# Decoder layer on eight cores: first loads and first norms in another order, gates by tanh

## The chip, the cores and the metric

The kernel runs on the 8 NeuronCores of one Trainium2 chip. Each core has its own engines: TensorE (PE, matmuls), VectorE (DVE), ScalarE (ACT), GpSimd (POOL) and SyncE (SP), and 16 DMA engines that carry the transfers which SP and POOL issue. The cores work on separate token rows and don't wait for each other. The metric is the device time in microseconds of the slowest core; of the kernel before, three runs gave 2766.44 to 2771.46, median 2768.69.

## The reference

One layer of a decoder (D = 1024, FFN width 2816) over a prompt group (2 x 8192 tokens) and a sample group (128 x 8 tokens with key/value caches), all with the same weights:

```python
h = x + 0.5 * SwiGLU_1(rms(x))
z = rms(h) @ W_in            # q_A k_A v_A | q_B k_B v_B | gate_A | gate_B
o_A = sliding-window attention (8 q heads / 2 kv heads, 129 keys, sinks)
o_B = 3 dilated groups x 4 heads over 4 kv heads, mixed by softmax denominators
h = h + (sigmoid(gate_A) * (o_A @ W_a) + sigmoid(gate_B) * (o_B @ W_b)) @ W_out
h = h + cross_attn(rms(h), mem_k, mem_v)      # 256 memory rows, 4 heads
h = h + 0.5 * SwiGLU_2(rms(h))
y = rms_final(h)
```

`mem_k` and `mem_v` of the prompt are `rms(mem) @ W_mem_k` and `rms(mem) @ W_mem_v`. The outputs are y and the new keys and values. The gates are (B, S, 1024) each, and `sigmoid(g) = (1 + tanh(g / 2)) / 2`.

## The kernel before

A core owns 2176 rows (17 tiles of 128) and recomputes the keys and values of 2048 rows ahead of them (its halo). Rows go in blocks of four tiles (five with the sample tile). A planner, `plan`, writes one list of steps (`self.steps`); each engine walks through the list and emits its own part of every step, so the position of a step in the list is its order on every engine and on both DMA queues. Semaphores tie the engines together, above all "bank full" and "bank free" of the eight PSUM banks, which the planner hands out in turn (`take`).

Stage 1 (`plan1`) does FFN 1 for eight blocks, the first of them four halo tiles. A block's FFN is 22 items (`plan_gu`): 16 matmuls of 128x512, tanh on ScalarE (`act_gu`, L1525), two multiplications on VectorE (L1672, L1678); then the down projection (`plan_dn`, L1334). Weights are jobs of up to 128 x 4096 in three slots. At their first use POOL reads them as f32 and casts them to bf16 in the transfer (`pool_ahead`, L1839); later uses come from a bf16 copy, `wscr`, over SP's queue. A w_gu job serves two items, and a job is issued when a step that needs the job three before has come up on POOL.

A norm of one tile has three steps. `na`: ScalarE squares the tile and sums (L1512), POOL makes the reciprocal root in two small operations (L1855, L1857). `nb`: VectorE scales the tile by it and by the gain vector into one of two buffers `u` (L1656). `nc`: TensorE transposes the result (8 matmuls of 128x128, L1300), ScalarE (odd norms) or VectorE (even ones) copies it out of PSUM (L1518, L1663). The square writes its useless elementwise result into the same `u` buffer, so it waits for the transpose of the norm two before.

The program's start: SP issues rope table, sinks, two gain vectors (broadcast to 128 partitions), four tiles `xh`, two memory tiles `xm`, then waits. POOL issues identity and masks and then reaches the `na` steps of six norms, four of the first block and two of the memory (`plan_memory`), ahead of the first `gu` step with its weight jobs. TensorE waits for identity and masks ahead of everything, VectorE for rope and sinks.

Stage 2 is the sample attention, stage 3 (`plan3`) the rest. The gates are computed there: `ga` for chunk 0 (`act_ga`, L2559), `gh` (`act_gh`, L2548 to L2551) for chunks 1 to 3, placed between 16 dilated attention units of dilation 16, and their sigmoids are stored to DRAM (`sgd`). A unit is S (scores on TensorE, row maximum on VectorE, L1773, exp on ScalarE, L1612), T (transpose of the probabilities, copy L1790) and V (L1489); the store of its result to `ob_d` is issued by POOL. Every second iteration there has also a norm of a tile of a later chunk. The sigmoids multiply the branch products in `dve_br` (L2651, L2653), and `dve_rows` (L2670) adds the output projection to the residual. Each change of ScalarE's function table is an instruction of its own, ACT_TABLE_LOAD, which the compiler puts ahead of the operation that needs it.

## Time and profile before

| | |
|---|---|
| median of three runs | 2768.69 us |
| profiled execution | 2769.4 us |
| its span, slowest core (core 7) | 2767.9 us |
| the other cores | 2736.0 to 2766.6 us |
| PE busy | 2334.1 us (84%) |
| DVE busy | 1209.6 us (44%) |
| ACT busy | 918.8 us (33%) |
| POOL busy | 391.5 us (14%) |
| mean granted TensorE clock, core 7 | 0.940 |

The profile is of one execution on the slowest core. Busy times overlap; a busy TensorE is not TensorE at its peak, since matmuls are pipelined. The share that an engine is busy says little of what a change there is worth: the timeline, with the idle time before a row and what ended it, tells that. In such a row "[8.95 <-DMA arena<-w_gu]" means that the engine stood 8.95 us and that a w_gu transfer released it. `arena` is the one tensor of on-chip memory in which all buffers lie, `ps` the PSUM banks. Queue q0 is POOL's, q1 SP's. The clock is the TensorE clock that was granted, as a share of full speed.

### The profile page before, as it was taken

Reading aid. Unit: us, or ns where it says so; the run is one execution under the profiler, and the core shown is the slowest. Engines: PE = TensorE matmul, PEld = TensorE weight load, DVE = VectorE, ACT = ScalarE, POOL = GpSimd, SP = SyncE. Lnnn points to the kernel's source line nnn. Section 1 sums busy time; section 2 is a strip of 40 time slices with the busy share of each in tenths; the row PEclk is TensorE's granted clock in tenths of the full one; section 3 lists DMA queues with packets and bytes.
Section 4 is the critical chain, followed back from the end, with each engine's and each line's share of the span. In section 5 each row is a group of like instructions: output and inputs, shape, how many; then the busy total and the mean of one; then the engine's idle time right before and its main releaser. Section 6 shows DMA issues by size and latency. Waiting matters only on the chain.

```text
span 2767.9 us, 44606 instructions; the slowest of 8 cores (2736.0 to 2767.9 us)
## 1 busy us (share of the span) xinstructions
PE 2334.1 (84%) x13976; PEld 1162.5 (42%) x13976; DVE 1209.6 (44%) x2452; ACT 918.8 (33%) x2194; POOL 391.5 (14%) x815
## 2 busy tenths in 40 slices
PE   3999797899999999988888867776788789788996
PEld 1445343444444444444544433343343344344553
DVE  2334143454555554544543333424442643744442
ACT  1122121344453353444444377342031122123220
POOL 1010110111111111123343112111000000000100
PEclk9999899899999999999999987888899899898998
DMA  6999997555455535357698863659568634543432
GB/s 144 175 162 215 220 246 175 183 171 168 164 170 172 190 126 181 126 141 185 143 171 178 197 194 117 172 149 223 169 152 185 219 129 150 201 175 113 162 122 92
DMA packets 108818, 465.60 MB, mean 168 GB/s; under 512 B 21456, under 2 KB 34384, under 8 KB 73136
## 3 DMA queue, kind: packets, MB, share of 16 engines
q1 hardware_dynamic: 68192, 317.60, 34.3%
q0 software_dynamic: 40400, 145.15, 28.1%
q8 instruction: 122, 2.00, 0.3%
q14 instruction: 104, 0.85, 0.1%
HBM read 470.30 MB, written 102.31 MB: 207 GB/s over the span
## 4 chain that ended last, share of the span: by engine, by line
PE 55%; DMA 19%; ACT 8%; issue 7%; DVE 6%; SPq 2%; POOL 2%; DVEq 0%; ACTq 0%; POOLq 0%
PE ps L1314 20%; PE ps L1334 14%; DMA arena<-w_gu 5%; PE ps L1350 4%; DMA wscr<-arena 4%; ACT arena L1612 3%; PE ps L2476 2%; PE ps L2433 2%; DMA arena<-w_d 2%; DMA o_kv<-arena 2%; DMA arena<-wscr 1%; DVE arena L1773 1%; PE ps L1300 1%; SPq L2755 1%; DMA arena<-cdk 1%
## 5 line engine op out<-in xcount | busy, mean ns | idle before, releaser
L1314 PE MATMUL ps<-arena 128*128 128x512 bf16 x4224 | 973.9, 387 | 87.0 <-DMA arena<-w_gu 50.6
L1314 PEld LDWEIGHTS ps<-arena 128*128 128x128 bf16 x4224 | 412.0, 100 | 571.4 <-issue 134.0
L1334 PE MATMUL ps<-arena 128*128 128x512 bf16 x2200 | 494.6, 384 | 16.2 <-DMA arena<-w_d 16.1
L1672 DVE SCALAR_TENSOR_TENSOR arena<-arena,ps 128x512 f32<-128x512 f32 x264 | 181.3, 687 | 477.6 <-ACT arena L1525 477.6
L1525 ACT ACTIVATE arena<-ps 128x512 f32<-128x512 f32 x264 | 158.2, 599 | 529.7 <-PE ps L1314 519.2
L1334 PEld LDWEIGHTS ps<-arena 128*128 128x128 bf16 x2200 | 214.6, 99 | 272.6 <-issue 31.9
L1656 DVE SCALAR_TENSOR_TENSOR arena<-arena 128x1024 bf16<-128x1024 f32 (+1 forms) x136 | 173.7, 1281 | 233.3 <-POOL arena L1857 232.8
L1612 ACT ACTIVATE arena<-ps,arena 128x256 bf16<-128x256 f32 x384 | 176.7, 473 | 207.8 <-DVE arena L1773 207.6
L1678 DVE TENSOR_TENSOR arena<-ps,arena 128x512 bf16<-128x512 f32 x264 | 182.1, 690 | 67.0 <-PE ps L1314 57.5
L1512 ACT ACTIVATE arena<-arena 128x1024 bf16<-128x1024 f32 x136 | 143.1, 1053 | 177.1 <-DVE arena L2670 61.3
L1855 POOL TENSOR_SCALAR arena<-arena 128x1 f32<-128x1 f32 x136 | 27.0, 199 | 1061.3 <-ACT arena L1512 1053.1
L1350 PE MATMUL ps<-arena 128*128 128x512 bf16 (+1 forms) x680 | 165.1, 393 | 1.3 <-DMA arena<-w_in 1.1
L1773 DVE TENSOR_REDUCE arena<-ps 128x2 f32<-128x512 f32 x192 | 122.7, 683 | 64.2 <-PE ps L1434 44.7
L1518 ACT ACTIVATE arena<-ps 128x1024 bf16<-128x1024 bf16 x59 | 60.4, 1024 | 224.2 <-PE ps L1300 224.1
L1300 PE MATMUL ps<-arena 128*128 128x128 bf16 x952 | 75.7, 228 | 66.6 <-DVE arena L1656 66.6
L1690 DVE SCALAR_TENSOR_TENSOR arena<-ps,arena 128x512 f32<-128x512 f32 x100 | 68.1, 689 | 99.2 <-PE ps L1334 98.5
L2433 PE MATMUL ps<-arena 128*128 128x512 bf16 x384 | 102.6, 423 | 8.7 <-ACT arena L1612 6.6
L2476 PE MATMUL ps<-arena 128*128 128x512 bf16 x408 | 96.9, 399 | 11.8 <-DMA arena<-w_out 6.1
L1300 PEld LDWEIGHTS ps<-arena 128*128 128x128 bf16 x952 | 64.2, 102 | 90.9 <-issue 72.6
L1663 DVE COPY arena<-ps 128x1024 bf16<-128x1024 bf16 x60 | 41.2, 686 | 131.6 <-PE ps L1300 131.5
L1350 PEld LDWEIGHTS ps<-arena 128*128 128x128 bf16 x680 | 65.5, 101 | 72.3 <-issue 11.5
L1857 POOL TENSOR_TENSOR arena<-arena 128x1 f32<-128x1 f32 x136 | 86.5, 636 | 20.3 <-POOL arena L1855 0.9
(216 smaller groups left out, 2324.8 us busy)
## 6 DMA issues: line engine op xcount, KB each, us to landing
arena<-wscr SPq DMA_DIRECT2D x171, 1024.0 KB, 5.7
wscr<-arena SPq DMA_DIRECT2D x42, 1024.0 KB, 11.8
arena<-w_gu POOLq DMA_DIRECT2D x33, 1024.0 KB, 14.0
arena<-hs SPq DMA_DIRECT2D x30, 512.0 KB, 16.2
arena<-wscr SPq DMA_DIRECT2D x18, 768.0 KB, 5.1
arena<-w_d POOLq DMA_DIRECT2D x12, 1024.0 KB, 12.7
arena<-xo SPq DMA_DIRECT2D x17, 512.0 KB, 13.7
hs<-arena POOLq DMA_DIRECT2D x17, 512.0 KB, 11.2
```

The costliest lines, as they stand in the source:

```text
L1300: ins = e.transpose(out=self.psb(f)[:, k * 128:(k + 1) * 128], in_=u[:, k * 128:(k + 1) * 128], identity=self.identb)
L1314: ins = e.matmul(self.ps[f.i][:, 0:512], lhsT=wv[:, w, k, col], rhs=self.uT1[:, k, 0:512], start=(k == 0), stop=(k == 7))
L1334: ins = e.matmul(self.ps[f.i][:, :], lhsT=self.hT[:, s.f0 + k, x * 128:(x + 1) * 128], rhs=wv[:, k, :], start=(s.part == 0 and k == 0), st ...
L1350: ins = e.matmul(self.ps[f.i][:, 0:nw], lhsT=self.uTm[:, k, n.col:n.col + 128], rhs=wv[:, k, :], start=(k == 0), stop=(k == 7))
L1525: e.activation(out=t[:, 0:512], in_=self.ps[s.g.i][:, :], func=AF.Tanh, scale=0.5).then_inc(self.free[s.g.i], 1)
L1612: ins = e.activation(out=P[:, h * 256:(h + 1) * 256], in_=self.ps[f.i][:, (h % 2) * 256:(h % 2) * 256 + 256], func=AF.Exp, bias=ost[:, k, ...
L1656: e.scalar_tensor_tensor(out=self.x[n.t.slot] if n.gain == GFINAL else self.u[n.i % 2], in0=self.x[n.t.slot], scalar=self.rs[:, n.i % 8:n. ...
L1672: e.scalar_tensor_tensor(out=t[:, 0:512], in0=t[:, 0:512], scalar=1.0, in1=self.ps[g.i][:, :], op0=ALU.add, op1=ALU.mult).then_inc(self.fr ...
L1678: e.tensor_tensor(out=self.hT[:, s.f, 0:512], in0=self.ps[u.i][:, :], in1=t[:, 0:512], op=ALU.mult).then_inc(self.free[u.i], 1)
L1773: e.tensor_reduce(out=out, in_=self.ps[f.i][:, :].rearrange("p (h k) -> p h k", h=2), axis=AX.X, op=ALU.max, negate=True).then_inc(self.s_ ...
L2433: ins = e.matmul(self.ps[f.i][:, :], lhsT=wv[:, s.w, k, col], rhs=b.uTp[:, k, 0:512], start=(k == 0), stop=(k == 7))
L2476: ins = e.matmul(self.ps[f.i][:, :], lhsT=act[:, k, x * 128:(x + 1) * 128], rhs=wv[:, k, :], start=(k == 0), stop=(k == s.kc - 1))
```

## The change

It has three parts.

1. The order of the first loads. `xh` is issued first on SP's queue, then the first gain, then rope, sinks, the memory gain and `xm`. On POOL's queue the identity is followed by the first three w_gu jobs, and the masks come after them. Each wait for these constants moves to their first use.
2. The first norms. The six first norms are "early": their squares write into `junk`, six buffers in memory that is free then, and don't wait for a transpose; the wait moves to the scaling. Both copies of norms 0 to 3 are ScalarE's. The memory norms' steps move into the first block's FFN items: square and scaling behind items 3 and 5 (f = 2 and 4), transposes behind items 5 and 7.
3. The gates. ScalarE makes `tanh(g / 2)`; VectorE multiplies by `(1 + tanh)`, which is twice the sigmoid; the factor 0.5 goes into the residual add of the output projection.

```diff
+        self.junk = [self.arena[:, self.o_K16 // 2 + i * 1024:self.o_K16 // 2 + i * 1024 + 1024] for i in range(6)]
...
     def plan_na(self, n):
         n.i = len(self.norms)
+        n.early = n.i < 6
+        if n.i >= 2 and self.norms[n.i - 2].uT is not None and not n.early:
+            self.plan_nc(self.norms[n.i - 2])
...
-        n.ev = "act" if n.i % 2 else "dve"
+        n.ev = "act" if n.i % 2 or n.i < 4 else "dve"
...
-    def plan_memory(self):
+    def plan_memory(self, f):
...
+        if f in (2, 4):
+            x = f // 2 - 1
...
             self.plan_na(n)
             self.plan_nb(n)
...
+        if f in (4, 6):
+            self.plan_nc(self.memn[f // 2 - 2])
+        if f == 6:
+            self.plan_gain(1, GMIX, [(self.s_u, self.memn[1].i + 1)])
...
         self.plan_load(bl[0])
+        self.step("const").at = 0
+        self.step("const").at = 1
         for n in self.norm1(bl[0]):
             self.plan_na(n)
+        for n in bl[0].n1:
             self.plan_nb(n)
             self.plan_nc(n)
-        self.plan_memory()
...
-        e.activation(out=self.u[n.i % 2], in_=self.x[n.t.slot], func=AF.Square, ...)
+        e.activation(out=self.junk[n.i] if n.early else self.u[n.i % 2], in_=self.x[n.t.slot], func=AF.Square, ...)
...
         e.wait_ge(self.s_rstd, n.i + 1)
+        if n.early and n.i >= 2:
+            self.filled(e, self.before(n))
...
         e.dma_start(out=self.identb, in_=self.ident_d[:, :]).then_inc(self.s_c[0], 16)
+        e.memset(self.mhalf, -0.5).then_inc(self.s_const, 1)
+        self.pool_at = 0
+        self.pool_ahead(e, self.pl.jobs[0])
         e.dma_start(out=self.masks, in_=self.masks_d[:, :, :]).then_inc(self.s_c[1], 16)
...
-            e.activation(out=g[:, s.w * tb:s.w * tb + 512], in_=self.ps[f.i][:, :], func=AF.Sigmoid).then_inc(self.free[f.i], 1)
+            e.activation(out=g[:, s.w * tb:s.w * tb + 512], in_=self.ps[f.i][:, :], func=AF.Tanh, scale=0.5).then_inc(self.free[f.i], 1)
...
-        e.tensor_tensor(out=self.m[:, s.j, 0:n], in0=self.ps[s.a.i][:, :], in1=ga[:, 0:n], op=ALU.mult).then_inc(self.free[s.a.i], 1)
+        e.scalar_tensor_tensor(out=self.m[:, s.j, 0:n], in0=ga[:, 0:n], scalar=1.0, in1=self.ps[s.a.i][:, :], op0=ALU.add, op1=ALU.mult).then_inc(self.free[s.a.i], 1)
...
-            e.tensor_tensor(out=x[:, c], in0=self.ps[f.i][:, :], in1=x[:, c], op=ALU.add).then_inc(self.free[f.i], 1)
+            if s.name == "out":
+                e.scalar_tensor_tensor(out=x[:, c], in0=self.ps[f.i][:, :], scalar=0.5, in1=x[:, c], op0=ALU.mult, op1=ALU.add).then_inc(self.free[f.i], 1)
+            else:
+                e.tensor_tensor(out=x[:, c], in0=self.ps[f.i][:, :], in1=x[:, c], op=ALU.add).then_inc(self.free[f.i], 1)
```

What this does to the order, at the program's start. In the rows below a line number is that of the kernel whose row it is, and "x4" means four such instructions in a row. First SP's queue, before:

```order
L1929 DMA arena<-rope 128x792
L1930 DMA arena<-sink 128x16
L1932 DMA arena<-gains 128x1024 x2
L1957 DMA arena<-xh 128x1024 x4
L1957 DMA arena<-xm 128x1024 x2
L2724 DMA arena<-gains 128x1024
L1957 DMA arena<-xo 128x1024 x5
```

and now:

```order
L1979 DMA arena<-xh 128x1024 x4
L1954 DMA arena<-gains 128x1024
L1951 DMA arena<-rope 128x792
L1952 DMA arena<-sink 128x16
L1954 DMA arena<-gains 128x1024
L1979 DMA arena<-xm 128x1024 x2
L2749 DMA arena<-gains 128x1024
L1979 DMA arena<-xo 128x1024 x5
```

The four tiles (`xh`) and the first gain have moved ahead of rope and sinks; the memory tiles (`xm`) are now last of the first loads.

POOL from its first transfer on, before (L1855 and L1857 are the two operations of a norm; six such pairs stand ahead of the weights):

```order
L1822 DMA arena<-ident 128x128
L1823 DMA arena<-masks 128x2048
L1824 MEMSET arena 128x8
L1855 TENSOR_SCALAR arena<-arena 128x1
L1857 TENSOR_TENSOR arena<-arena 128x1
L1855 TENSOR_SCALAR arena<-arena 128x1
...
L1857 TENSOR_TENSOR arena<-arena 128x1
L1839 DMA arena<-w_gu 128x4096 x11
L1839 DMA arena<-w_d 128x4096 x2
```

and now (L1876 and L1878 are that pair):

```order
L1842 DMA arena<-ident 128x128
L1843 MEMSET arena 128x8
L1860 DMA arena<-w_gu 128x4096 x3
L1846 DMA arena<-masks 128x2048
L1876 TENSOR_SCALAR arena<-arena 128x1
L1878 TENSOR_TENSOR arena<-arena 128x1
...
L1878 TENSOR_TENSOR arena<-arena 128x1
L1860 DMA arena<-w_gu 128x4096
L1876 TENSOR_SCALAR arena<-arena 128x1
L1878 TENSOR_TENSOR arena<-arena 128x1
L1860 DMA arena<-w_gu 128x4096
```

Three weight jobs stand ahead of the masks and of all norms, and the two pairs of the memory norms (the last two) stand between single weight jobs.

ScalarE's first instructions with their waits, before (L1512 square, L1518 copy out of PSUM, L1525 tanh of an FFN item):

```order
L1512 ACTIVATE arena<-arena 128x1024 [waits x_loaded0]
L1512 ACTIVATE arena<-arena 128x1024 [waits x_loaded1]
L1518 ACTIVATE arena<-ps 128x8x128 [waits bank_full1]
L1512 ACTIVATE arena<-arena 128x1024 [waits x_loaded2,bank_full0]
L1512 ACTIVATE arena<-arena 128x1024 [waits x_loaded3,bank_full1]
L1518 ACTIVATE arena<-ps 128x8x128 [waits bank_full3]
L1512 ACTIVATE arena<-arena 128x1024 [waits x_loaded4,bank_full2]
L1512 ACTIVATE arena<-arena 128x1024 [waits x_loaded5,bank_full3]
L1518 ACTIVATE arena<-ps 128x8x128 [waits bank_full5]
L1525 ACTIVATE arena<-ps 128x512 [waits bank_full6]
```

and now (L1529 square, L1535 copy, L1542 tanh):

```order
L1529 ACTIVATE arena<-arena 128x1024 [waits x_loaded0]
L1529 ACTIVATE arena<-arena 128x1024 [waits x_loaded1]
L1529 ACTIVATE arena<-arena 128x1024 [waits x_loaded2]
L1529 ACTIVATE arena<-arena 128x1024 [waits x_loaded3]
L1535 ACTIVATE arena<-ps 128x8x128 [waits bank_full0]
...
L1535 ACTIVATE arena<-ps 128x8x128 [waits bank_full3]
L1542 ACTIVATE arena<-ps 128x512 [waits bank_full4]
...
L1542 ACTIVATE arena<-ps 128x512 [waits bank_free5,bank_full0]
L1529 ACTIVATE arena<-arena 128x1024 [waits x_loaded4]
L1542 ACTIVATE arena<-ps 128x512 [waits bank_free7,bank_full2]
...
L1529 ACTIVATE arena<-arena 128x1024 [waits x_loaded5]
...
L1535 ACTIVATE arena<-ps 128x8x128 [waits bank_full3]
```

The four squares stand together and wait for their tiles alone, the four copies follow, and the squares of the two memory tiles (x_loaded4 and x_loaded5) stand between the tanhs of the FFN items. The order of stage 3 is as it was.

## Rows read from the trace of the kernel before

**Rows 1.** The timeline, all engines, 0 to 140 us: start, duration, engine, line [idle before].
```profile
2.91 5.05 SPq L1957 DMA_DIRECT2D arena<-xh  x4
...
17.71 1.28 ACT L1512 ACT_TABLE_LOAD   x1 [17.71 <-DMA arena<-xh]
...
33.52 1.27 DVE L1656 SCALAR_TENSOR_TENSOR arena<-arena 128x1024 bf16<-128x1024 f32 x1
...
34.94 1.01 PE L1300 MATMUL ps<-arena 128*128 128x128 bf16 x8 [2.14 <-DVE arena L1656]
...
36.05 1.02 ACT L1518 ACTIVATE arena<-ps 128x1024 bf16<-128x1024 bf16 x1 [5.87 <-PE ps L1300]
...
40.98 1.67 POOL L1839 DMA_DIRECT2D arena<-w_gu  x3
...
52.59 15.30 PE L1314 MATMUL ps<-arena 128*128 128x512 bf16 x64 [8.95 <-DMA arena<-w_gu]
...
134.95 5.34 PE L1334 MATMUL ps<-arena 128*128 128x512 bf16 x24
```

**Rows 2.** TensorE's waits in 52 to 135 us: total us, times, longest.
```profile
PE ps L1314 <- DMA arena<-w_gu: 13.2, 6, 9.0
```

**Rows 3.** DMA queues in 16:18, 44:46, 52:54 us: packets, MB, share of 16 engines.
```profile
q1 hardware_dynamic: 203, 0.75, 100.0%
...
q0 software_dynamic: 38, 0.31, 90.3%
...
q0 software_dynamic: 39, 0.32, 90.7%
...
q1 hardware_dynamic: 38, 0.16, 20.4%
```

**Rows 4.** Groups by line, ScalarE, whole run: count, busy us, mean ns, idle before.
```profile
L1612 ACT ACT_TABLE_LOAD x18 | 23.1, 1283 | 25.7 <-DVE arena L1773 25.6
...
L2548 ACT ACT_TABLE_LOAD x18 | 23.1, 1283 | 3.5 <-PE ps L2433 3.2
```

**Rows 5.** The chain of waits in 1590 to 1930 us, shares by line.
```profile
by line: PE ps L2433 17.4%; issue 10.9%; SPq L2755 7.3%; ACT arena L1612 5.8%; PE ps L2453 4.4%; DMA arena<-w_gu 4.2%; ACT L1612 4.2%; DMA arena<-w_out 3.6%; DMA wscr<-arena 3.3%; PE ps L2476 2.7%; ACT L2548 2.4%; DMA ob_d<-arena 2.2%; DMA 
```

**Rows 6.** The timeline, one pair of attention units with a norm.
```profile
1659.68 1.28 ACT L1612 ACT_TABLE_LOAD   x1 [3.65 <-DVE arena L1773]
...
1661.05 0.58 PE L1489 MATMUL ps<-arena 128*128 128x64 bf16 x8 [5.93 <-DVE arena L1790]
...
1663.79 3.19 PE L2433 MATMUL ps<-arena 128*128 128x512 bf16 x8
...
1664.22 0.60 ACT L2548 ACTIVATE arena<-ps 128x512 bf16<-128x512 f32 x1
...
1664.84 1.28 ACT L1612 ACT_TABLE_LOAD   x1
...
1670.78 1.06 ACT L1512 ACTIVATE arena<-arena 128x1024 bf16<-128x1024 f32 x1
...
1675.88 1.28 ACT L1612 ACT_TABLE_LOAD   x1 [3.96 <-DVE arena L1773]
```

**Rows 7.** The timeline, three rows near table loads, 1600 to 1860 us.
```profile
1607.64 1.29 DVE L1773 TENSOR_REDUCE arena<-ps 128x2 f32<-128x512 f32 x2 [3.03 <-PE ps L1434]
...
1613.85 3.57 PE L2433 MATMUL ps<-arena 128*128 128x512 bf16 x8 [5.75 <-ACT arena L1612]
...
1859.64 0.61 PE L1482 MATMUL ps<-arena 128*128 128x128 bf16 x8 [1.87 <-ACT arena L1629]
```

**Rows 8.** Two stretches: length, PE, PEld, DVE, ACT, POOL busy, clock, DMA share, GB/s.
```profile
1450.00:1560.00 110.00, 101.85 (x622) 53.12 (x619) 38.23 (x78) 41.30 (x92) 29.45 (x64) 0.98 0.77 174
...
1600.00:1725.00 125.00, 80.81 (x557) 39.13 (x556) 43.73 (x71) 93.29 (x197) 19.95 (x38) 0.80 0.50 165
```

**Rows 9.** Groups by line, VectorE, whole run.
```profile
L1672 DVE SCALAR_TENSOR_TENSOR arena<-arena,ps 128x512 f32<-128x512 f32 x264 | 181.3, 687 | 477.6 <-ACT arena L1525 477.6
...
L2670 DVE TENSOR_TENSOR arena<-ps,arena 128x512 f32<-128x512 f32 x68 | 47.0, 691 | 66.6 <-PE ps L2476 66.4
```

More of the change, by code:

```diff
@@ L391, in plan_na, with plan_nb, before @@
         n.i = len(self.norms)
+        n.early = n.i < 6
+        if n.i >= 2 and self.norms[n.i - 2].uT is not None and not n.early:
+            self.plan_nc(self.norms[n.i - 2])
+        self.norms.append(n)
+        self.step("na").n = n
+    def plan_nb(self, n):
         if n.i >= 2 and self.norms[n.i - 2].uT is not None:
             self.plan_nc(self.norms[n.i - 2])
-        self.norms.append(n)
-        n.old = self.norms[n.i - 2].tr if n.i >= 2 else None
-        self.step("na").n = n
-    def plan_nb(self, n):
         self.step("nb").n = n
+    def before(self, n):
+        return self.norms[n.i - 2].tr if n.i >= 2 else None
     def plan_nc(self, n):
@@ L645, in sample_slot @@
             self.slot_sample()
-    def plan_memory(self):
-        self.memn = []
-        for x in range(2):
-            t = Rec()
-            t.src, t.row = self.xm, 128 * x
-            t.slot, t.after = self.xfree.pop(0)
-            t.nload = self.pl.nth(("x", t.slot))
-            self.step("ld").t = t
+    def plan_memory(self, f):
+        if f == 0:
+            self.memn, self.memt = [], []
+            for x in range(2):
+                t = Rec()
+                t.src, t.row = self.xm, 128 * x
+                t.slot, t.after = self.xfree.pop(0)
+                t.nload = self.pl.nth(("x", t.slot))
+                self.step("ld").t = t
+                self.memt.append(t)
+        if f in (2, 4):
+            x = f // 2 - 1
+            t = self.memt[x]
             n = self.new_norm(t, GMEMKV, self.MU, 128 * x, [(self.s_x[t.slot], 16 * t.nload)])
@@ L1505, in act_na @@
             e.wait_ge(*w)
-        if n.old:
-            self.filled(e, n.old)
-        elif n.i >= 2:
-            e.wait_ge(self.s_u, n.i - 1)
+        if not n.early:
+            if self.before(n):
+                self.filled(e, self.before(n))
+            else:
+                e.wait_ge(self.s_u, n.i - 1)
         if n.i >= 8:
             e.wait_ge(self.s_ve, n.i - 7)
-        e.activation(out=self.u[n.i % 2], in_=self.x[n.t.slot], func=AF.Square, accum_out=self.ss[:, n.i % 8:n.i % 8 + 1]).then_inc(self.s_ss, 1)
+        e.activation(out=self.junk[n.i] if n.early else self.u[n.i % 2], in_=self.x[n.t.slot], func=AF.Square, accum_out=self.ss[:, n.i % 8:n.i % 8 + 1]).then_inc(self.s_ss, 1)
     def act_nc(self, e, s):
@@ L1653, in dve_nb @@
         e.wait_ge(self.s_rstd, n.i + 1)
+        if n.early and n.i >= 2:
+            self.filled(e, self.before(n))
         i, k = n.gs
@@ L1699, in dve_qj @@
         c16 = self.rope[:, t.cs, 0:8].unsqueeze(1).unsqueeze(1).to_broadcast([128, n, 2, 8])
+        if s.rp == 0:
+            e.wait_ge(self.s_c[2], 16)
+            e.wait_ge(self.s_c[3], 16)
         if s.rt_old:
@@ L1928, in sp_const @@
     def sp_const(self, e, s):
-        e.dma_start(out=self.rope, in_=self.rope_d[:, :, :]).then_inc(self.s_c[2], 16)
-        e.dma_start(out=self.sinkt, in_=self.sink_d[:, :]).then_inc(self.s_c[3], 16)
-        for i, g in enumerate((GFFN1, GMEMKV)):
-            e.dma_start(out=self.gain[i], in_=self.gains_d[g:g + 1, :].to_broadcast([128, D])).then_inc(self.s_gain[i], 16)
+        if s.at:
+            e.dma_start(out=self.rope, in_=self.rope_d[:, :, :]).then_inc(self.s_c[2], 16)
+            e.dma_start(out=self.sinkt, in_=self.sink_d[:, :]).then_inc(self.s_c[3], 16)
+        g = (GFFN1, GMEMKV)[s.at]
+        e.dma_start(out=self.gain[s.at], in_=self.gains_d[g:g + 1, :].to_broadcast([128, D])).then_inc(self.s_gain[s.at], 16)
     def sp_ahead(self, e, job):
@@ L2558, in act_ga @@
             e.wait_ge(self.full[f.i], f.k)
-            e.activation(out=out[:, 0:512], in_=self.ps[f.i][:, :], func=AF.Sigmoid).then_inc(self.free[f.i], 1)
+            e.activation(out=out[:, 0:512], in_=self.ps[f.i][:, :], func=AF.Tanh, scale=0.5).then_inc(self.free[f.i], 1)
         if s.tail:
@@ L2656, in dve_br @@
             e.wait_ge(self.full[f.i], f.k)
-            e.tensor_tensor(out=self.m[:, s.j, 512:640], in0=self.ps[f.i][:, 0:128], in1=ga[:, 512:640], op=ALU.mult)
-            e.tensor_tensor(out=self.bt[:, 512:640], in0=self.ps[f.i][:, 128:256], in1=gb[:, 512:640], op=ALU.mult).then_inc(self.free[f.i], 1)
+            e.scalar_tensor_tensor(out=self.m[:, s.j, 512:640], in0=ga[:, 512:640], scalar=1.0, in1=self.ps[f.i][:, 0:128], op0=ALU.add, op1=ALU.mult)
+            e.scalar_tensor_tensor(out=self.bt[:, 512:640], in0=gb[:, 512:640], scalar=1.0, in1=self.ps[f.i][:, 128:256], op0=ALU.add, op1=ALU.mult).then_inc(self.free[f.i], 1)
         e.wait_ge(self.free[s.a.i], s.a.fr)
```

24 lines of the change are left out of this document (10 added, 14 removed).

## The prediction

> **What bounds the kernel now.** I read the per-core table first, then busy shares, TensorE's waits and the chain of waits, and the timeline where the diff acts. TensorE is busy 84% of the span, so an edit pays only where TensorE stands still or on the chain that leads back to it. Two such places belong to this change.
>
> The start. The first row tiles are issued at 2.91 us, the first square waits until 17.71, the norm chain releases POOL to issue the first weights at 40.98, and the first FFN matmul starts at 52.59, after 8.95 us of nothing but waiting for w_gu [rows 1]. The FFN items then run to the down projection at 134.95, with w_gu waits of 13.2 us in six pieces, the first of 9.0; the other five make 4.2 [rows 1, 2].
>
> The gates. ScalarE reloads its tables between the softmax's exp (L1612) and the gates' sigmoid (L2548): two groups of 18 loads, 1283 ns each [rows 4]. Ahead of the stretch with the gates, tanh, exp, square and copy all run on one load, that of 17.71 [rows 1], so tanh in the gates needs none. In the chain of waits from 1590 to 1930 us the pieces of ScalarE that name no tile are those loads: 4.2% and 2.4% of 340 us, 22.4 us [rows 5]. There ScalarE is busy 93.3 of 125 us and TensorE only 80.8 [rows 8].
>
> **The start, part by part.** New order: xh, then the first gain on SP's queue; ident and three w_gu jobs on POOL's; masks, rope, sink, the second gain and xm behind. When does the last of the things that the norms need land? It is the first gain, 640 packets of 4 KB deep in SP's queue (512 of xh, 128 of gain). Alone, that queue moved 203 packets in 2 us; the weight queue alone moved 38 packets of 8 KB in 2 us; together they took 39 and 38, one for one, and the weights kept their pace [rows 3]. The tiles are issued at about 1 us, the weights at about 2.3 and flow, by my estimate, from 4.6; so some 200 packets go ahead. The other 440 pair with the 384 of three weight jobs: 20 us at 19 a us; I take 23, because the first job needed 11.6 us from issue to use with xo beside it [rows 1]. So the gain lands near 28 us. Bounds: if the two queues did not slow each other, it lands near 10, and the first weight job (about 3 + 11.6) sets the FFN's start near 20; if the weights and all else went first (20 us of weights, 12 of tiles, gains, rope and xm, 4 of masks), it lands at 40.
>
> By then all four squares are done (they write six junk buffers now, without waiting for a transpose). What remains behind the gain: four VectorE scalings of 1.27, of which the third and fourth wait for the transpose two before, so about 5.3 us, then one transpose 1.01 and one copy 1.02 [rows 1], with gaps 7.6. FFN start: 28 + 7.6 = 35.6, against 52.59: 17.0 saved (5 to 32 by the bounds). The two memory norms leave this chain; before, they were the last third of it.
>
> All three weight jobs are then there, and each later one is issued as a slot frees, against two jobs of matmuls in the other slots, which take 15.3 us [rows 1]. The 4.2 us of waits go; xo now starts only behind the memory norms, so it crowds the later jobs: I leave 0.5 us of waits (0 to 4.2). The memory norms' 16 transposes run between FFN items: 1.5 us added to TensorE, from 1.01 a tile at its low clock [rows 1] downward. Their squares and scalings (1.06 and 1.27 us, [rows 1, 6]) lie on engines that wait for TensorE between items. Moved waits: PE waits for the masks only at the first attention unit, VectorE for rope and sink only at the first rotation, both long loaded: nothing. Behind POOL's wait for a memory square stands the next w_gu issue; the square follows within an FFN item, so nothing either. Start in all: 17.0 + 4.2 - 1.5 - 0.5 = 19.2 us.
>
> **The gates, part by part.** Tanh replaces sigmoid; the factor one half moves into the residual add. Instruction counts stay. VectorE's ops change form, not time: scalar_tensor_tensor 687 ns against tensor_tensor 691 [rows 9]. So all that moves is the loads, and I follow what is late next.
> - 1600 to 1614: TensorE stands 5.75 us at 1613.85 for the third unit's exp [rows 7]. Its row maximum was there at 1608.3; without loads the exp is far enough at 1609.5. Saved 4.3 (0 to 5.75).
> - Five pairs of units that carry a norm. In the one shown, ScalarE starts at 1659.68 and reaches the Square at 1670.78, four loads and 11.1 us later; Square, POOL, VectorE's scaling and the next maximum then take a fixed 5.1 to 1675.88, while TensorE stood 5.93 [rows 6]. Without loads (5.13 us) ScalarE would wait for the gate matmuls, which end at 1666.98: sigmoid and copy make the Square 1668.6, 2.2 sooner. At the higher clock those eight matmuls take 1.9 us (64 took 15.30, [rows 1]) and not 3.19, which makes it up to 3.5. I take 2.6 each: 13.0 (0 to 25.7). The wait for the norm chain stays, and is what is late next.
> - One load in the mixing chain near 1757: 1.3 [rows 4].
> - The cross-attention units at 1846 to 1860: three loads on the chain, 3.85; the gate matmuls between them limit it. TensorE's wait at 1859.64 is 1.87 [rows 7]; I take 3.1 (1.9 to 3.85).
> Gates in all: 21.7 us, close to the 22.4 of the chain.
>
> The load follows the sigmoid at once: 1664.22 + 0.60, load at 1664.84 [rows 6], so a switch costs 1.28 and I count no more. The Trainium skill (ScalarE: Activation LUTs, What ACT_TABLE_LOAD costs) puts another 1.38 us of drain on every switch, 2.66 in all; by that the gates' share would be about twice mine, an estimate of 45 us. The trace shows no such gap.
>
> **The sum.** The profiled execution took 2769.4 (span 2767.9). 2769.4 - 19.2 - 21.7 = 2728.5. It lay 0.7 above the median of the runs, so I predict 2728. Nothing between cores waits, and all queues hang on TensorE's progress, so an early start should carry to the end.
>
> **Rivals.**
> - Crowding: the weights push the gain to 40 us. FFN start 47.6, start worth 7 instead of 19: 2740. For it: the first queue's packets are slow when others mix in; against: one for one [rows 3].
> - The loads were cover: the norm chain, and the stores of attention outputs behind POOL, take their place and the gates give 8: 2742. For it: ScalarE still waits 3.65 with every load in place [rows 6].
> - More than forecast: tiles run ahead of the weights, FFN start near 20, or TensorE keeps its high clock through shorter gaps (0.80 there now [rows 8]): 2712.
> - More than the load goes: ScalarE's pipe also empties at each switch, in time that the load's row doesn't hold, and with the load as much again is freed; the chain's 22.4 becomes 45, and the time 2705. Against: the sigmoid and the load abut [rows 6]. It is what the Trainium skill's page named above would make of it.
> - Given back: the stretch from 1870 us, where the chain passes SP's queue and stores to wscr [rows 5], absorbs half of it: 2748.
> - Slower: TensorE's granted clock falls because it rests less. Matmuls are 2334 us at 0.940; 41 us of them are lost when the clock reaches 0.924, and beyond 0.922 the kernel is slower by over 0.2%, at 2779 with 0.920. Against: it had 0.98 where it was busy 93%, and 0.80 where 65% [rows 8].
>
> **Chances.** Forecast 60% (own range 2716 to 2740), crowding 12%, loads were cover 12%, more 9%, drain 3%, given back 2%, slower 2%. The range 2708 to 2746 leaves out the drain case, the given-back and slower ones and the far ends of the start's bounds, about 15%. A measurement here tells 0.2% (5.5 us) from nothing. Faster 96%, the same 2%, slower 2%.
>
> **What would show it.** First FFN matmul near 36 us and three w_gu jobs landed before it; no w_gu wait over 1 us up to the down projection, which starts near 116; the first gain, not xh, released the first scaling. One table load in the whole run; the stretch from the first "16" unit to the last about 17 us shorter, and the 3.65 us waits still there. Wrong: an FFN start beyond 45; a tile or weight wait in its place; TensorE's clock below 0.93; new waits on stores to ob_d between the units.

## The result and the profile after

The changed kernel took 2737.92 us (median of 8 runs, 2726.43 to 2801.99); the kernel before, on the same chip in the same rounds, 2770.07. In some executions, whatever the kernel, the cores of one die show a lower granted clock and take some per cent longer; all ratios here leave those out. The ratio is 0.9887, 95% interval 0.9854 to 0.9921: 31 us faster. The forecast was 2728, 10 us too low; the time lies in the range and inside the likeliest case's own range of 2716 to 2740. The profiled execution took 2740.01 us, against 2769.4 before: 29.4 us where the sum had 40.9.

The head of the page of after (span, busy time, clock by slices, and the lines that carried terms before):

```profile
span 2738.5 us, 44304 instructions; the slowest of 8 cores (2700.1 to 2738.5 us)
...
PE 2308.7 (84%) x13718; PEld 1159.2 (42%) x13976; DVE 1208.9 (44%) x2450; ACT 863.5 (32%) x2152; POOL 390.0 (14%) x815
...
PEclk9999898999999999999999988898898899899998
...
L1629 ACT ACTIVATE arena<-ps,arena 128x256 bf16<-128x256 f32 x384 | 176.5, 473 | 253.5 <-DVE arena L1793 253.4
```

TensorE's share is still 84%, its mean granted clock 0.943 (0.940 before). The exp group (L1629) has no table load beside it any more; its idle time is the wait for the row maximum. On the slowest core the trace of before has 45 table loads in all, that of after one.

The timeline of after on its slowest core, 0 to 42 us (start, duration, engine, line, idle before and releaser), answers to [rows 1]:

```profile
1.07 1.80 SPq L1979 DMA_DIRECT2D arena<-xh  x4
...
2.30 1.61 POOL L1860 DMA_DIRECT2D arena<-w_gu  x3
2.91 0.53 SPq L1954 DMA_DIRECT2D arena<-gains  x1
...
4.93 1.28 ACT L1529 ACT_TABLE_LOAD   x1 [4.93 <-DMA arena<-xh]
...
24.92 1.06 ACT L1529 ACTIVATE arena<-arena 128x1024 bf16<-128x1024 f32 x1 [7.08 <-DMA arena<-xh]
...
33.25 5.10 DVE L1673 SCALAR_TENSOR_TENSOR arena<-arena 128x1024 bf16<-128x1024 f32 x4 [33.25 <-DMA arena<-gains]
...
40.77 1.44 PE L1328 MATMUL ps<-arena 128*128 128x512 bf16 x3 [1.26 <-ACT arena L1535]
```

The last square waited for its tile until 24.92, and the first scaling for the gain until 33.25. From there 7.5 us of norm chain lead to the FFN at 40.77. Then TensorE's waits of the same core in 28 to 130 us, which answer to [rows 2], and two groups of the DMA queues in 22 to 28 us, which answer to [rows 3] (packets, MB, share of 16 engines):

```profile
PE ps L1328 <- DMA arena<-w_gu: 5.9, 4, 3.2
```

```profile
q0 software_dynamic: 99, 0.68, 64.6%
q1 hardware_dynamic: 100, 0.35, 33.8%
```

POOL's queue (q0, here the weights) and SP's (q1, tiles, gain and what stands behind them) still go one for one, at 16.6 packets a us each: SP's queue moves 58 GB/s beside the weights. A weight job's way from issue to landing is in the page's last part (count, KB, median us):

```profile
arena<-w_gu POOLq DMA_DIRECT2D x33, 1024.0 KB, 14.0
```

**Stage by stage.** One core's clock and weights differ by several us from the next one's, so I read the same marks on all eight cores. A mark is the first matmul of its kind (the last column the last matmul of all). The number behind a run names its set: the kernels of one set ran in turn on one chip. The "16 units" are the attention units of dilation 16. The first two mark columns and the last are us from the span's start, the three between them lengths; all are means of the eight cores:

| run (set) | ratio to before | first FFN matmul | first down projection | first gate matmul of the 16 units to first branch matmul | branch to cross-attention | cross-attention to last gate matmul | last matmul |
|---|---|---|---|---|---|---|---|
| before (0) | 1 | 51.1 | 134.1 | 150.5 | 72.0 | 54.5 | 2734.7 |
| after (0) | 0.9887 | 39.7 | 124.1 | 136.2 | 69.1 | 49.1 | 2698.0 |
| e1 gates only (1) | 0.9906 | 50.7 | 132.3 | 133.9 | 69.5 | 49.7 | 2691.2 |
| e2 start only (1) | 0.9953 | 39.3 | 122.4 | 150.7 | 72.0 | 54.0 | 2705.4 |
| e4 one weight job (1) | 0.9873 | 31.2 | 114.1 | 135.2 | 69.8 | 49.5 | 2680.9 |
| e5 weight job behind tile 2 (2) | 0.9871 | 30.3 | 113.5 | 136.3 | 70.1 | 48.8 | 2678.2 |
| e6 next tiles late (2) | 0.9839 | 31.2 | 112.8 | 136.4 | 71.2 | 49.1 | 2673.1 |
| e7 reload first (2) | 0.9848 | 31.1 | 113.8 | 138.4 | 71.2 | 49.1 | 2677.7 |
| e8 all four (2) | 0.9837 | 30.9 | 112.0 | 137.9 | 71.2 | 49.0 | 2673.6 |
| e9 start held (3) | 0.9854 | 24.9 | 118.6 | 135.3 | 70.3 | 48.6 | 2679.0 |
| e10 held, and e6, e7 (3) | 0.9874 | 25.3 | 117.8 | 137.5 | 70.4 | 48.7 | 2679.9 |
| e11 after again (3) | 0.9881 | 38.0 | 120.7 | 134.8 | 70.9 | 49.3 | 2684.8 |
| e12 held, memory later (4) | 0.9842 | 24.9 | 110.0 | 135.2 | 69.2 | 49.3 | 2670.0 |

After itself reads 3.4 us differently at the down projection in sets 0 and 3, and 13 us at the last matmul; only lines of one set are compared closely. The run e3 is not in the table (granted clock 0.83 on four cores of its profiled execution); of it only the first 40 us are used.

### The profile page after: what moved, and what is told of

The parts are those of the page before. It is cut to its first block, busy times and chain, and to the rows that moved or that the text cites. A ratio compares the mean times of both kernels' runs of the same rounds, so it can differ in the third digit from the quotient of the medians.

```text
span 2738.5 us, 44304 instructions; the slowest of 8 cores (2700.1 to 2738.5 us)
## 1 busy us (share of the span) xinstructions
PE 2308.7 (84%) x13718; PEld 1159.2 (42%) x13976; DVE 1208.9 (44%) x2450; ACT 863.5 (32%) x2152; POOL 390.0 (14%) x815
## 4 chain that ended last, share of the span: by engine, by line
PE 53%; DMA 21%; issue 7%; DVE 7%; ACT 6%; SPq 3%; POOL 1%; another core or an unknown queue 1%; DVEq 0%; ACTq 0%; POOLq 0%
PE ps L1328 20%; PE ps L1348 14%; DMA arena<-w_gu 5%; DMA wscr<-arena 4%; PE ps L1364 3%; PE ps L2498 2%; ACT arena L1629 2%; DMA arena<-w_d 2%; PE ps L2455 2%; DMA o_kv<-arena 2%; DMA arena<-wscr 2%; DVE arena L1793 2%; PE ps L1314 1%; DMA ob_d<-arena 1%; DMA arena<-ob_d 1%
## 5 line engine op out<-in xcount | busy, mean ns | idle before, releaser
L1328 PE MATMUL ps<-arena 128*128 128x512 bf16 x4105 | 960.6, 388 | 88.9 <-DMA arena<-w_gu 43.4
L1348 PE MATMUL ps<-arena 128*128 128x512 bf16 x2148 | 488.9, 384 | 18.5 <-DMA arena<-w_d 15.1
L1542 ACT ACTIVATE arena<-ps 128x512 f32<-128x512 f32 x264 | 158.2, 599 | 520.3 <-PE ps L1328 506.0
L1629 ACT ACTIVATE arena<-ps,arena 128x256 bf16<-128x256 f32 x384 | 176.5, 473 | 253.5 <-DVE arena L1793 253.4
L1695 DVE TENSOR_TENSOR arena<-ps,arena 128x512 bf16<-128x512 f32 x264 | 182.2, 690 | 70.1 <-PE ps L1328 59.3
L1529 ACT ACTIVATE arena<-arena 128x1024 bf16<-128x1024 f32 x136 | 143.2, 1054 | 182.4 <-DVE arena L1707 42.9
L1876 POOL TENSOR_SCALAR arena<-arena 128x1 f32<-128x1 f32 x136 | 27.0, 199 | 1056.2 <-ACT arena L1529 1048.4
L1535 ACT ACTIVATE arena<-ps 128x1024 bf16<-128x1024 bf16 x61 | 62.4, 1023 | 223.8 <-PE ps L1314 223.7
L2455 PE MATMUL ps<-arena 128*128 128x512 bf16 x369 | 97.8, 417 | 9.7 <-issue 6.4
L2498 PE MATMUL ps<-arena 128*128 128x512 bf16 x399 | 95.9, 398 | 9.2 <-DMA arena<-w_mo 4.7
L1364 PEld LDWEIGHTS ps<-arena 128*128 128x128 bf16 x680 | 65.2, 100 | 72.9 <-issue 11.5
L1878 POOL TENSOR_TENSOR arena<-arena 128x1 f32<-128x1 f32 x136 | 84.8, 624 | 20.3 <-POOL arena L1876 0.9
```

The lines of the kernel that those rows point to most:

```text
L1328: ins = e.matmul(self.ps[f.i][:, 0:512], lhsT=wv[:, w, k, col], rhs=self.uT1[:, k, 0:512], start=(k == 0), stop=(k == 7))
L1348: ins = e.matmul(self.ps[f.i][:, :], lhsT=self.hT[:, s.f0 + k, x * 128:(x + 1) * 128], rhs=wv[:, k, :], start=(s.part == 0 and k == 0), st ...
L1364: ins = e.matmul(self.ps[f.i][:, 0:nw], lhsT=self.uTm[:, k, n.col:n.col + 128], rhs=wv[:, k, :], start=(k == 0), stop=(k == 7))
L1542: e.activation(out=t[:, 0:512], in_=self.ps[s.g.i][:, :], func=AF.Tanh, scale=0.5).then_inc(self.free[s.g.i], 1)
L1629: ins = e.activation(out=P[:, h * 256:(h + 1) * 256], in_=self.ps[f.i][:, (h % 2) * 256:(h % 2) * 256 + 256], func=AF.Exp, bias=ost[:, k, ...
L1695: e.tensor_tensor(out=self.hT[:, s.f, 0:512], in0=self.ps[u.i][:, :], in1=t[:, 0:512], op=ALU.mult).then_inc(self.free[u.i], 1)
```

## Experiments

**Half against half (e1, e2).** e1 is the kernel before with this alone (and the factor one half in the residual add); e2 is after with it taken back:

```diff
-            e.activation(out=g[:, s.w * tb:s.w * tb + 512], in_=self.ps[f.i][:, :], func=AF.Sigmoid)...
+            e.activation(out=g[:, s.w * tb:s.w * tb + 512], in_=self.ps[f.i][:, :], func=AF.Tanh, scale=0.5)...
-        e.tensor_tensor(out=self.m[:, s.j, 0:n], in0=self.ps[s.a.i][:, :], in1=ga[:, 0:n], op=ALU.mult)...
+        e.scalar_tensor_tensor(out=self.m[:, s.j, 0:n], in0=ga[:, 0:n], scalar=1.0, in1=self.ps[s.a.i][:, :], op0=ALU.add, op1=ALU.mult)...
```

> The kernel before with only the gates' activation and the three multiply-adds of the change, nothing of the start. My theory (the gates' part is worth what the sum said, 21.7 us, though not term by term): ratio to before 0.992, about 2747 to 2750 us; first down projection unmoved (within 1 us on the mean of the cores), first gate matmul of the window-16 stretch unmoved, that gate to the first branch matmul 13 to 15 us shorter, cross-attention 3 to 5 us shorter. Rival, a drain of 1.38 us with each load: 44 us off, 2725. Rival, the loads were cover for the norm chain: 8 us off, 2761. Rival, what after gained in the 16 units came with the start's shift: then under 10 us here and the rest in e2.

> The kernel after with Sigmoid and the old three operations put back: the start's part alone. My theory: mean of the cores 10 to 11 us earlier at the first down projection and 14 to 15 at the end of the attention stretch, ratio 0.9945 to 0.996, about 2755 to 2759 us; first FFN matmul at 40 to 41 us. The prediction's start term, 19.2 us, would give 2750. Rival (the two parts help each other): under 8 us alone.

Measured: 0.9906 (0.9887 to 0.9925) and 0.9953 (0.9939 to 0.9968). The gates are two thirds of the gain and the start one third, 26 and 13 us by these ratios; that is more than after's 31 together, and within the intervals. I had written that e1's first gate matmul of the 16 units would not move against before; it came 13 us earlier (1595.1 against 1607.9 us on the mean), though the edit changes only the first chunk's gates ahead of it and the first gate matmul of all was already 10.9 us earlier. That is scatter between sets 0 and 1, so e1 is read against e2. In their one set, e2 against e1: gate stretch 150.7 to 133.9, branches 72.0 to 69.5, cross-attention 54.0 to 49.7, together 23.6 us. Their start: 50.7 against 39.3 at the FFN, 132.3 against 122.4 at the down projection, and 10.9 us at the first gate matmul of all: what the start gains is held but does not grow. In e1's 16-unit stretch ScalarE was busy 59.0 us on core 6, in e2's 105.3; of the 46.3 us between them 44.9 are 35 loads of 1.28, and 1.1 are two activations that only e2's window still holds. The two windows, e1 first; the loads that e1 lacks are mostly of the groups of [rows 4] (length, then busy us and count of PE, PEld, DVE, ACT, POOL, then TensorE's clock, DMA share, GB/s):

```profile
1587.70:1725.60 137.90, 95.49 (x674) 48.92 (x685) 60.04 (x119) 59.03 (x173) 28.69 (x52) 0.83 0.53 179
```

```profile
1588.70:1739.80 151.10, 96.89 (x674) 49.94 (x685) 59.51 (x117) 105.31 (x210) 28.68 (x52) 0.81 0.47 162
```

So 46 us less on ScalarE brought 13 us on this core, 16.8 on the mean of the cores: the rest was beside other work. Both rivals for the size of the gates' part fall: the drain wanted 44 us, the loads as cover 8.

**What sets the FFN's start (e3, e4, e5).** e3 turns two steps round; e4 issues one weight job at the start; e5 issues it later:

```diff
# e3
+        self.step("const").at = 0
         self.plan_load(bl[0])
-        self.step("const").at = 0
# e4: in place of self.pool_ahead(e, self.pl.jobs[0])
+        j = self.pl.jobs[0]
+        self.pool_at = 1
+        e.dma_start(out=self.wslot[j.slot][:, 0:j.n], in_=self.w[j.name][j.g, :, 0:j.n])...
# e5: the same three lines, but in POOL's loop
+            if s.kind == "na" and s.n.i == 1:
```

> The kernel after with the first gain issued on SP ahead of the four row tiles. Theory A (what sets the FFN's start is how fast the SP queue moves beside the weight jobs, one packet of each queue in turn, about 17 a us): gain and tiles together still land at 33 us, only the order turns round; the fourth square begins at 33 and the first FFN matmul at 38 to 39.5 us against 40.8. Theory B (the broadcast of one row to 128 partitions is slow by itself): the tiles are done near 26 and the first FFN matmul comes at 34 to 36 us.

> The kernel after with one weight job issued at the very start instead of three; jobs 2 and 3 are issued by POOL behind its work for the first four norms. Theory A (the 8 KB weight packets take turns with the 4 KB tile packets and hold them to 17 a us, against 80 a us in the kernel before between 16 and 22 us): tiles and gain are landed at 19 to 22 us and the first FFN matmul begins at 27 to 30 us, with no weight wait above 2 us for job 2 or 3; the whole 8 to 13 us faster than after. Theory C (the SP queue is slow on its own, whatever runs beside it): first FFN matmul at 38 to 40 us and a weight wait more, the same time as after or slower.

> The kernel after, but POOL issues the first weight job behind its work on the second row tile (near 9 us) and jobs 2 and 3 behind the fourth. Theory A (packets of the two queues take turns; without an 8 KB packet beside them the tiles and the gain move at about 80 packets a us): tiles landed by 12 us, gain by 14 to 16, first FFN matmul at 20 to 25 us, against 40 in after and 31 with one job at the start; first down projection 104 to 109 us on the mean of the cores unless weight waits take it back; ratio to before 0.979 to 0.985. Theory C (SP's queue slow by itself): 31 us again. Counter-effect: jobs 2 and 3 come late, weight waits of 5 us or more among the first four items.

e3: first FFN matmul at 38.2 on the mean, in theory A's window (38 to 39.5): the order alone only turns round which of the two is last, the last tile or the gain. The ratio is 0.9885 (0.986 to 0.991), as after's. e4: 31.2, a little outside 27 to 30; the down projection 8 us earlier than in e2 of the same set. Little of that can be seen at the end: the ratio of 0.9873 (0.9848 to 0.9898) is 3 us from e3's, where I had 8 to 13, and the intervals overlap. Theory C (SP's queue is slow by itself) falls. The queues of e4 on core 3 in 22 to 28 us, against 100 packets in the same stretch of after:

```profile
q1 hardware_dynamic: 676, 1.81, 80.7%
q0 software_dynamic: 45, 0.25, 22.8%
```

That is 300 GB/s for SP's queue instead of 58. (Its packets are smaller here on the mean, so the GB/s tell more than the counts. In the last 2 us the next weight jobs flow again; in 24 to 26 us, without any, it moved 301 packets and 0.81 MB.) The timeline of e4, core 3:

```profile
20.91 1.06 ACT L1529 ACTIVATE arena<-arena 128x1024 bf16<-128x1024 f32 x1 [5.15 <-DMA arena<-xh]
...
24.05 5.10 DVE L1673 SCALAR_TENSOR_TENSOR arena<-arena 128x1024 bf16<-128x1024 f32 x4 [24.05 <-DMA arena<-gains]
...
31.57 4.62 PE L1328 MATMUL ps<-arena 128*128 128x512 bf16 x14 [1.26 <-ACT arena L1535]
```

The gain still is last, now at 24.05. e5 missed my 20 to 25: 30.3, ratio 0.9871 (0.983 to 0.991). The gain landed at 24.01 on the same core. Two things that I had left out held it. The masks, also on POOL's queue and now ahead of the weights, took turns with the tiles, packets of 4 KB on both sides. And the weight job, issued at 9.41 us, began to flow at 13.9, when 545 of the 640 packets of tiles and gain had started; the other 95 took 9 us beside it. The queues of e5 on core 3 in 8 to 13 us (masks and tiles), then in 14 to 22 us (weights and gain):

```profile
q0 software_dynamic: 118, 0.47, 59.9%
q1 hardware_dynamic: 150, 0.56, 38.6%
```

```profile
q0 software_dynamic: 111, 0.89, 68.8%
q1 hardware_dynamic: 136, 0.47, 33.7%
```

**The weight waits in the first FFN (e6).** On e4, the next block's five tiles wait for the 14th item:

```diff
+        if getattr(t, "b", None) is self.blocks[1]:
+            self.filled(e, self.blocks[0].gu[13].u)
         e.dma_start(out=self.x[t.slot], in_=t.src...
```

> One weight job at the start as in the run before with that change, and the five row tiles of the next block (2.5 MB) held back until the 14th FFN item. Theory D (the weight waits of 3 to 6 us in the first FFN are these loads beside the weight jobs): no weight wait over 0.5 us between items 4 and 14, first FFN matmul to first down projection 79 to 80 us against 83 to 84; the whole 3 us faster than with one weight job alone. Rival E (the weight stream is itself short of one job in 6.9 us): the waits stay within 1 us of what they were. Rival F: the held loads push the down projection's weights, and what is gained comes back there or at the norms of the next block (first seen 126 us in after).

First FFN matmul to down projection: 81.6 us, not the 79 to 80 that I had written, against 82.7 (e7) and 83.2 (e5) in the two kernels of its set without the edit, and 84.4 in after. Summed over cores 0, 3 and 6 the waits for w_gu are 4.6 us, against 10.7 in e4, 10.6 in e5 and 9.4 in e7; core 0 still had 3.5 of them, and cores 3 and 6 had 1.9 and 1.1 us of waits for w_d behind, which e4 had not. TensorE's waits on core 3 in 32 to 130 us, e4, then e6:

```profile
PE ps L1328 <- DMA arena<-w_gu: 4.0, 3, 2.0
```

```profile
PE ps L1348 <- DMA arena<-w_d: 1.9, 2, 1.1
...
PE ps L1328 <- DMA arena<-w_gu: 0.8, 1, 0.8
```

So theory D holds in part and F in part; it is worth 1.1 to 1.6 us of the FFN. The whole, 0.9839 (0.9794 to 0.9885), cannot be told from e4.

**The first gate matmul of the 16 units (e7).** V16 holds these units' values, whose first four loads stand on SP's queue just ahead; the fifth gate job is the weights that this matmul reads, reloaded from `wscr`, also over SP. The row of before that I used named ScalarE's exp as what released TensorE at 1613.85 [rows 7]. In after no load stands before that exp, and the wait is still 5.69 us. e7, on e4, issues the reload of the fifth gate job ahead of the V16 loads on SP (there the first loads of V16 are held until the next reload is out):

```diff
+            if s.kind == "v16" and s.ch < 2:
+                held.append(s)
+                continue
...
                 self.sp_ahead(e, s.job)
+                while held and self.sp_at > at:
+                    self.sp_v16(e, held.pop(0))
```

> One weight job at the start, and the reload of the fifth gate job issued ahead of the four loads of V16 instead of behind them. Theory G (TensorE's stand before the first gate matmul of the first window-16 stretch ends with this reload's landing): first V16 load to first gate matmul 10 to 12 us on the mean instead of 13 to 15, the stand there 1 to 3 us instead of 5 to 6. Rival H (the exponentials before it end it, as the row of before says, so the table loads had a part): unchanged at 5 to 6 us. Whole: 0 to 3 us faster than with one weight job alone, the lower end if the V matmul then waits for V16.

The stand before that matmul is gone on all eight cores of e7, and on all sixteen of e8 and e10, which have the same edit. In nine runs without it (before, after, e1, e2, e4, e5, e6, e9, e11), 60 of 72 cores show it, 0.3 to 6.8 us long. The way from the first V16 load to the gate matmul is 10.0 us in e7, against 13.5 in e5 and 14.1 in e6. The trace of after puts the same wait down to different things on different cores. Core 5, core 3 and core 6:

```profile
PE ps L2455 <- DMA arena<-wscr: 3.2, 1, 3.2
```

```profile
PE ps L2455 <- ACT arena L1629: 3.0, 1, 3.0
```

```profile
PE ps L2455 <- issue: 5.7, 1, 5.7
```

It was the reload: theory G. From the first gate matmul of all (chunk 0's) to this one it takes 50.6 us on the mean in e7 and 50.7 in e8, against 53.3 in e5 and 53.1 in e6. Most of the saving is given back, though: from this matmul to the first branch matmul it takes 138.4 us instead of 136.3 and 136.4. On core 3 it is seen in one piece: TensorE stands 8.3 us at the first V matmul behind it, for VectorE's copy (L1810), where in after it stood 3.7 there and 3.0 before the gate matmul. Ratio 0.9848 (0.981 to 0.9885), no difference to e4 or e5 that could be told.

**Together, and the start held (e8 to e12).** e8 has e3, e5, e6 and e7 together; e9 is e3 with the first weight job behind the first tile's work on POOL and one wait on SP, so that no table, second gain or memory row goes beside it; e10 adds e6 and e7 to e9; e11 is after; e12 is e9 with the memory norms six items later:

```diff
# e9
         if s.at:
+            e.wait_ge(self.s_w[0], 16)
             e.dma_start(out=self.rope, in_=self.rope_d[:, :, :])...
# e12
-        if f in (2, 4):
+        if f in (8, 10):
-        if f in (4, 6):
+        if f in (10, 12):
```

> All four together on the kernel after: first gain ahead of the tiles, first weight job behind the second tile's work on POOL, next block's tiles held to item 14, the reload ahead of V16. If the savings add: first FFN matmul at 18 to 22 us, first down projection near 99 to 103 us, the whole 25 to 30 us faster than after and ratio to before 0.977 to 0.981. If the weights' late jobs or the held tiles take it back, ratio 0.983 or more.

> Only the start, on the kernel after: first gain ahead of the tiles, first weight job behind the first tile's work on POOL (near 12 us), jobs 2 and 3 behind the fourth, and SP holds the tables, the second gain and the memory rows until the first weight job has landed. Theory A (packets in turns, so what is not needed first must not be issued first): scaling of the fourth tile done at 22 to 24 us as with all four changes, and the weights landed by 23 to 25 instead of 30, so first FFN matmul at 24 to 26 us; 5 us earlier at the first down projection than with one weight job at the start (114.1), unless jobs 2 and 3 are late by 2 us or more. Rival (the queue of weight jobs needs 14 us for its first megabyte whatever runs beside it): first FFN matmul at 27 us or later.

> The run before with the next block's tiles held to item 14 and the reload ahead of V16 as well. If the small savings hold: 1 to 3 us below the start alone, ratio to before 0.980 to 0.983; if they are nothing by themselves: the same within 1 us.

> The kernel after, unchanged, on the same chip in the same rounds: 0.988 to 0.990 of before, first FFN matmul 39 to 41 us on the mean of the cores, first down projection 124. Against it the two runs above read directly: the start should be worth 14 to 16 us at the first FFN matmul and 12 to 16 us at the end.

> The start as held in the run e9, with the memory norms and their transposes beside FFN items 9 to 13 instead of 3 to 7 (the gain for the next norms and the next block's tiles follow them on SP). In e9 TensorE stood 9.9 us at 44 us for the memory rows, which SP had held back. If that stand is all that e9 lost: first FFN matmul at 24 to 26 us, no wait for a VectorE scaling after it, first FFN matmul to first down projection 82 to 84 us instead of 93.7, first down projection 106 to 109; ratio to before 0.981 to 0.984. Rival (starting earlier only moves the shortage of weights): weight waits of 8 us or more and first down projection at 112 or later, ratio 0.986.

e8: 0.9837 (0.9806 to 0.9867), not 0.977 to 0.981, and the FFN at 30.9, not 18 to 22. The norms were done near 24.5; now the weights were last. Its timeline, core 3:

```profile
16.20 0.61 POOL L1855 DMA_DIRECT2D arena<-w_gu  x1
...
23.52 1.02 ACT L1535 ACTIVATE arena<-ps 128x1024 bf16<-128x1024 bf16 x1 [1.25 <-PE ps L1314]
30.52 9.84 PE L1328 MATMUL ps<-arena 128*128 128x512 bf16 x36 [7.10 <-DMA arena<-w_gu]
```

e11, after again, gave 0.9881 (0.9827 to 0.9934), with the FFN at 38.0 and the down projection at 120.7, a little ahead of the 39 to 41 and 124 that I had written.

e9 (0.9854, 0.9792 to 0.9916) put the FFN at 24.9, in theory A's window and 13.1 us ahead of e11's, and then lost most of it: down projection at 118.6, 2.1 us ahead of e11's and behind e4's 114.1, and the last matmul 5.8 ahead, where I had 12 to 16. On core 3 the weight waits made only 3.6 us; its timeline shows one stand, and what led to it:

```profile
50.10 1.06 ACT L1529 ACTIVATE arena<-arena 128x1024 bf16<-128x1024 f32 x1 [13.84 <-DMA arena<-xm]
...
54.10 1.01 PE L1314 MATMUL ps<-arena 128*128 128x128 bf16 x8 [9.90 <-DVE arena L1673]
```

The memory rows, held back on SP, landed at 50 us, and their transposes stand in TensorE's order beside FFN items 5 and 7. e12 moves them: first FFN matmul to down projection 85.1 us (93.7 in e9, and I had 82 to 84), down projection at 110.0, 1 us beyond the 106 to 109 that I had written, 14 us before after's in set 0 and 11 before e11's. The memory transposes now wait for nothing; its timeline, core 3:

```profile
68.23 0.61 PE L1314 MATMUL ps<-arena 128*128 128x128 bf16 x8
...
75.82 0.61 PE L1314 MATMUL ps<-arena 128*128 128x128 bf16 x8
```

What it still loses is weight waits, 1.9 to 5.7 us by core (5.6 on core 3). Ratio 0.9842 (0.9797 to 0.9887). Its last matmul comes at 2670.0 on the mean against 2684.8 in e11, but the two are of different sets and their intervals overlap: that it beats after is likely and not shown. Faster than before it is. The same goes for every one of e4 to e10: their starts are earlier than after's, and their ratios cannot be told from it. e10, 0.9874 (0.9821 to 0.9927): nothing to be seen over e9, as its second case had it (last matmul 2679.9 against 2679.0).

## Why the prediction came out as it did

- **Start of the FFN, 17.0 us: mis-sized, 11.4.** The mechanism was the one forecast: the first gain, not a tile, released the first scaling, and the norm chain behind it took 7.5 us (I had 7.6). The term that was wrong is the gain's landing: near 28 us, measured 33.25 on the slowest core and 32.2 on the mean. My working of it missed three times, and not always to the same side. The weights flowed later than my 4.6 us: their first packet started at 6.7 us on the slowest core (6.7 to 8.1 on the others), and 294 of the 640 packets of tiles and gain had started by then, not 200. The pace beside the weights was lower: 16.6 packets a us instead of 19. And the gain had a tail: 600 of the 640 packets had ended at 25.1 us, the last at 32.2, while packets of rope and sinks, which stand behind them in the queue, already went. I take it that the 16 DMA engines were not equally far; no run tests that. The Trainium skill (DMA: Bandwidth & Descriptors, Queues, rings and completion order) has each DMA engine turn from queue to queue packet by packet; by that rule the trace agrees, 99 packets against 100 in 22 to 28 us. What I did not ask is whether the second and third weight job had to be there: e4, without them, has the FFN's start 8.1 us earlier than e2 of the same set.
- **Weight waits, 4.2 gone and 0.5 left: wrong.** 5.9 us remained on the slowest core, 2.7 to 5.7 on the others, 4.3 on the mean where before had 4.0. I reasoned that later loads start as slots free; so they do, but a job takes 14.0 us from issue to landing in the median, against two jobs of matmuls, 14.1 us (7.07 us for 32). There is no slack, with or without a good start. The page of before has the same 14.0, and I had not used it. The 15.3 us that I set against two jobs [rows 1] are for the very first 64 matmuls, which are slower: in after the first ones start 0.43 us apart, later ones 0.22. e6 shows that the next tiles are only a part of it. Memory transposes, 1.5: two pieces of 0.61 in the trace, 1.2.
- **Start in all, 19.2: measured 10.0** at the first down projection and 9.9 between e1 and e2. Against the expected mark of 116 it was 124.1 (121.3 to 127.9 by core). This is the step that failed, by 9 us: 5.6 of them are the gain's late landing, the rest the weight waits that stayed.
- **First gates term, 4.3 at 1600 to 1614: nothing came.** From the first V16 load to the gate matmul 14.3 us before and 15.3 after; 13.9 in e1 and 13.2 in e2. I read [rows 7] as a wait for exp. It was the weight reload; e7 took it away.
- **Five pairs at 2.6 and the load near 1757, 14.3: measured 14.3** between the traces of before and after (150.5 to 136.2) and 16.8 between e2 and e1. The 3.65 us waits stayed as written, 3.66 and 3.67 in after. Four pairs that carried a norm take 13.4, 11.9, 14.5 and 12.5 us from exp to exp instead of 15.0, 15.0, 16.2 and 15.0: 2.2 a pair, not 2.6. The rest came elsewhere in the stretch, and some of it by TensorE's clock, 0.83 instead of 0.79 on core 6: PE's busy time in the stretch fell by 3.3 us. So the equal sums are luck in part.
- **Cross-attention 3.1: measured 5.4** (4.3 between e2 and e1). On core 0 the waits behind exp went from 4.3 to 1.3 us, near the 3.1 that I had; the rest of its 8.1 is TensorE's busy time, 42.8 to 37.3, at a granted clock of 0.93 instead of 0.82. That was my rival "more than forecast" in small. And 2.9 us came in the branch stretch, which I had not counted; there, on core 6, the wait for w_out is 3.2 instead of 7.2 us, but in e1 it is 5.8 against e2's 6.7, with 2.5 us gained there on the mean. The cause of this part stays open.
- **Gates in all, 21.7: 22.5 on the mean of the cores**, 23.6 between e2 and e1, 26 by e1's ratio. That the sum came so near is luck: its first term paid nothing, and cross-attention and branches paid 5.2 us that it did not have. With 35 loads gone in the 16 units ScalarE's busy time fell by their own 1.28 each; all 44 are 56 us, of which the kernel's time got 22 to 26. The drain that the Trainium skill states (ScalarE: Activation LUTs, What ACT_TABLE_LOAD costs), by my estimate worth 45 us here, does not show in these runs.
- **The sum.** 19.2 + 21.7 = 40.9 us against 36.7 on the mean of the cores (last matmul 2734.7 to 2698.0). After the gates nothing was given back: from the last gate matmul to the end 849.8 before, 850.2 after. The slowest core tells 29.4, because it lay 10 us behind the mean of the cores' spans before and 18 in the profiled execution after. So of the 11.5 us by which the profiled time missed, 4.2 are the sum's terms, and 7.3 are which core was slowest; the 9 us that the start lacked were in part made good in the attention stretches before the gates, where after ran another 4.5 us closer (14.5 us ahead by the first gate matmul, from 10.0). Between e1 and e2 that was 1 us, so I take it for the scatter of clocks.
- **Rivals.** Crowding had the right mechanism and went half its way: 33 us, between my 28 and its 40. That the loads were cover, the drain, given back and slower did not happen; TensorE's mean clock was 0.943. Of the signs that I named, one table load in the whole run, the gain as the releaser of the first scaling and the 3.65 us waits were there, and TensorE never waited for a store to `ob_d`; an FFN start near 36, no weight wait over 1 us (there was one of 3.2) and the down projection near 116 were not.

## What to carry to other kernels

At a start, issue first what the first result needs, and only that: here every load beside it, with large packets above all, took turns with it. But what is held back has to be followed to its reader in the in-order engines, or the gain is paid back there, as in e9. An earlier start is also not yet an earlier end: e4 to e10 and e12 had the FFN's start 7 to 15 us ahead of after's, and no ratio can be told from after's. A busy engine's removed work pays only where it ends a wait: here 46 us less on ScalarE gave 13 on one core in that stretch. And a wait of several semaphores is read on all cores before a cause is taken from one.

## What the runs showed of the hardware

- Two queues shared the DMA engines packet for packet: 99 against 100 in 6 us of after, mostly 8 KB against mostly 4 KB. In e4, with weights beside it only in the last 2 of 6 us, SP's queue moved 676 packets, 1.81 MB instead of 0.35.
- A weight job of 1 MB took 14.0 us from issue to landing in the median of after, about twice the 7.07 us of its 32 matmuls: three slots nearly do, and 5.9 us of waits were left.
- A table load took 1.28 us of ScalarE, and 35 of them gone freed 44.9 us of its busy time and next to nothing more.
- The four row tiles of after landed at about 5, 7.7, 16.7 and 24.9 us, the third and fourth beside the weights; with one weight job (e4) the last came at 20.9.
- The releaser named for one and the same wait differed by core: a DMA, ScalarE, or "issue".
